# A recurrent layer's preparation in another order, with three pieces of arithmetic moved or dropped

## The diff under test

It is all in `rwkv_prepare`. ScalarE squares k with k_k as scale and also makes kk from it, and makes the factor of the final k, 1 + (a - 1) k_a, as one scaled and biased pass over a, with 1 - k_a in a new small tile `edge`. On VectorE the final k is then one product. The dot products and bonuses no longer stand in the last loop; they go first, and TensorE takes them in turn with the norm sums. W gets a column of ones ahead of each 64, so that the exclusive decay is W read one column back: `dcs`, Wp and their exponential are gone. `wc` comes from an exponential on ScalarE. The b products follow each key product. The sample decay is one exponential for all chunks, and the transpose sets stand between the broadcasts of the norms. The names below are those of the quoted kernel; `edge` is new, `norms`, `dots` and `decays` are helper functions that hold the instructions named in them.

The exponentials of the second chunk stand behind four sample copies. The diff, cut to its core:

```diff
@@ -995,17 +996,24 @@
...
-        dcs = [sb(f"dcs{u}", [P, SEQ]) for u in range(2)]
-        W, Wp, iW = ([sb(f"{n}{u}", [P, SEQ]) for u in range(2)] for n in ("W", "Wp", "iW"))
+        W = [sb(f"W{u}", [P, N, CH + 1]) for u in range(2)]
+        iW = [sb(f"iW{u}", [P, SEQ]) for u in range(2)]
...
+        edge = sb("edge", [P, KC])
...
+
+        def at(n, c=1):
+            return sg[n].sem, sg[n].at(c)
+
+        def chunks(x):
+            return x.rearrange("p (n i) -> p n i", i=CH)
...
@@ -1014,9 +1022,9 @@
-            for n, i in enumerate((R, V, K, KK, W_, B)):
+            for n, i in enumerate((R, V, W_, K, KK, B)):
@@ -1030,151 +1038,168 @@
...
+            def norms(c):
+                pe.wait_ge(*at("kksq_ready", c + 1))
...
+            def dots(c):
+                pe.wait_ge(*at("rk_ready", c + 1))
+                if c >= 2:
+                    pe.wait_ge(*at("bonus_ready", c - 1))
+                for half in range(2):
+                    mm = pe.matmul(dot[c % 2][:, half, 0:HALF], blk[:, :], rk[c % 2][:, half * HALF:(half + 1) * HALF],
+                                   start=True, stop=True)
+                mm.then_inc(sg["dot_ready"].sem, 1)
+            turn(pe, r, pt)
+            pe.wait_ge(const_in.sem, const_in.at(64))
+            for c in range(KC + 1):
+                if c < KC:
+                    norms(c)
+                if c:
+                    dots(c - 1)
+                if c == 4:
+                    pe.wait_ge(tok_ready.sem, tok_ready.at(1))
+                    turn(pe, v, pt)
+            pe.wait_ge(*at("inv_ready"))
...
+                if c < 2:
+                    pe.wait_ge(*at("bonus_ready", KC - 1 + c))
+                else:
+                    pe.wait_ge(*at("kkn_ready", c - 1))
...
+                if c == 2:
+                    pe.wait_ge(tok_ready.sem, tok_ready.at(2))
+                    pe.wait_ge(*at("decay_ready"))
+                    turn(pe, s, pt)
+                if c == 5:
+                    pe.wait_ge(tok_ready.sem, tok_ready.at(3))
+                    turn(pe, k, pt)
+            pe.wait_ge(*at("kkn_ready", KC))
...
+            turn(pe, kk, pt)
+            pe.wait_ge(*at("b_final", KC))
...
+            def decays(c):
+                u = c % 2
+                act.wait_ge(*at("cs_ready", c + 1))
+                if c >= 2:
+                    act.wait_ge(*at("exp_used", c - 1))
+                act.activation(W[u][:, :, 1:CH + 1], chunks(cs[u][:, :]), ACT.Exp, scale=-DECAY)
+                act.activation(iW[u][:, :], cs[u][:, :], ACT.Exp, scale=DECAY)
+                act.activation(wc[:, c, :].rearrange("p (n o) -> p n o", o=1), chunks(cs[u][:, :])[:, :, CH - 1:CH], ACT.Exp,
+                               scale=-DECAY).then_inc(sg["exp_ready"].sem, 1)
+            for c in range(KC):
+                if c >= 2:
+                    act.wait_ge(*at("nsum_ready", c - 1))
+                act.activation(sq[c % 2][:, :], k[:, c, :], ACT.Square, scale=par[:, MIX.index("k_k"), c:c + 1]
+                               ).then_inc(sg["kksq_ready"].sem, 1)
+                act.activation(kk[:, c, :], k[:, c, :], ACT.Identity, scale=par[:, MIX.index("k_k"), c:c + 1])
+                if c == 0:
+                    act.wait_ge(*at("edge_ready"))
+                if c >= 2:
+                    act.wait_ge(*at("k_final", c - 1))
+                act.activation(tmp[c % 2][:, :], a[:, c, :], ACT.Identity, bias=edge[:, c:c + 1],
+                               scale=par[:, MIX.index("k_a"), c:c + 1]).then_inc(sg["t_ready"].sem, 1)
+                if c == 1:
+                    token_rows(0, R, pt)
+            act.wait_ge(*at("nsum_ready", KC))
+            act.activation(halves(inv[:, :]), nsum[:, :, 0:HALF], ACT.Sqrt).then_inc(sg["norm_ready"].sem, 1)
...
+            act.activation(s[:, :, SEQ:T], s[:, :, SEQ:T], ACT.Exp, scale=-DECAY).then_inc(sg["decay_ready"].sem, 1)
+            decays(0)
+            token_rows(2, W_, pt)
+            token_rows(3, K, pt)
+            token_rows(4, KK, pt)
...
+            for c in range(1, KC):
+                decays(c)
...
+            dve.tensor_scalar(edge[:, :], par[:, MIX.index("k_a"), :], -1.0, 1.0, ALU.mult, ALU.add
+                              ).then_inc(sg["edge_ready"].sem, 1)
+            for u in range(2):
+                dve.memset(W[u][:, :, 0:1], 1.0)
+            def final(c):
+                dve.wait_ge(*at("t_ready", c + 1))
+                dve.tensor_tensor(k[:, c, :], k[:, c, :], tmp[c % 2][:, :], ALU.mult).then_inc(sg["k_final"].sem, 1)
+                dve.wait_ge(*at("k_final", c + 1))
+                if c >= 2:
+                    dve.wait_ge(*at("dot_ready", c - 1))
+                dve.scalar_tensor_tensor(out=rk[c % 2][:, :], in0=r[:, c, :], scalar=par[:, MIX.index("r_k"), c:c + 1],
+                                         in1=k[:, c, :], op0=ALU.mult, op1=ALU.mult).then_inc(sg["rk_ready"].sem, 1)
+            def bonuses(c):
+                dve.wait_ge(*at("dot_ready", c + 1))
+                dve.tensor_tensor(halves(bonus[:, c, :]), dot[c % 2][:, :, 0:HALF], halves(v[:, c, :]), ALU.mult
+                                  ).then_inc(sg["bonus_ready"].sem, 1)
+            def sums(c):
+                if c >= 2:
+                    dve.wait_ge(*at("exp_ready", c - 1))
+                dve.tensor_tensor_scan(out=cs[c % 2][:, :], data0=reset[:, :], data1=s[:, c, 0:SEQ], initial=0.0,
+                                       op0=ALU.mult, op1=ALU.add).then_inc(sg["cs_ready"].sem, 1)
...
+                final(c)
+                if c:
+                    bonuses(c - 1)
+            bonuses(KC - 1)
+            dve.wait_ge(*at("norm_ready"))
...
+            dve.wait_ge(const_in.sem, const_in.at(64))
+            sums(0)
+            sums(1)
...
+                dve.wait_ge(*at("bc_ready", c + 1))
...
+                dve.wait_ge(*at("kkn_ready", c + 1))
+                dve.tensor_tensor(a[:, c, :], a[:, c, :], kk[:, c, :], ALU.mult).then_inc(sg["b_final"].sem, 1)
+            dve.wait_ge(*at("b_final", KC))
...
+                if 1 <= c and c + 1 < KC:
...
+                dve.wait_ge(*at("exp_ready", c + 1))
+                for x, f in ((kk, W[u][:, :, 0:CH]), (r, W[u][:, :, 1:CH + 1]), (a, chunks(iW[u][:, :])),
+                             (k, chunks(iW[u][:, :]))):
+                    ins = dve.tensor_tensor(chunks(x[:, c, 0:SEQ]), chunks(x[:, c, 0:SEQ]), f, ALU.mult)
...
+        sg[n].close(KC)
+    for n in once:
+        sg[n].close(1)
...
```

More of the change, by code:

```diff
@@ L1050, in _ @@
                 mm.then_inc(sg["bc_ready"].sem, 1)
[L1051 to L1057, removed]
-                pe.wait_ge(sg["rk_ready"].sem, sg["rk_ready"].at(c + 1))
-                if c >= 2:
-                    pe.wait_ge(sg["bonus_ready"].sem, sg["bonus_ready"].at(c - 1))
-                for half in range(2):
-                    mm = pe.matmul(dot[c % 2][:, half, 0:HALF], blk[:, :], rk[c % 2][:, half * HALF:(half + 1) * HALF],
-                                   start=True, stop=True)
-                mm.then_inc(sg["dot_ready"].sem, 1)
+                if c == 2:
[6 more added lines that the diff above has]
+            pe.wait_ge(*at("kkn_ready", KC))
             pe.wait_ge(tok_ready.sem, tok_ready.at(4))
-            pe.wait_ge(sg["exp_ready"].sem, sg["exp_ready"].at(KC))
-            turn(pe, s, pt)
-            pe.wait_ge(sg["norm_ready"].sem, sg["norm_ready"].at(1))
-            pe.wait_ge(b_final.sem, b_final.at(KC))
+            turn(pe, kk, pt)
+            pe.wait_ge(*at("b_final", KC))
             turn(pe, a, nsum)
@@ L1074, in _ @@
         def _(act):
-            for c in range(KC):
-                act.wait_ge(sg["kk_ready"].sem, sg["kk_ready"].at(c + 1))
-                if c >= 2:
-                    act.wait_ge(sg["nsum_ready"].sem, sg["nsum_ready"].at(c - 1))
-                act.activation(sq[c % 2][:, :], kk[:, c, :], ACT.Square).then_inc(sg["kksq_ready"].sem, 1)
-            act.wait_ge(sg["nsum_ready"].sem, sg["nsum_ready"].at(KC))
-            act.activation(halves(inv[:, :]), nsum[:, :, 0:HALF], ACT.Sqrt).then_inc(sg["norm_ready"].sem, 1)
             def token_rows(n, i, src):
@@ L1087, in token_rows @@
                                ).then_inc(tok_ready.sem, 1)
-            token_rows(0, R, pt)
-            token_rows(1, V, pt)
-            for c in range(KC):
-                u = c % 2
-                if c == 2:
-                    token_rows(2, K, pt)
-                    token_rows(3, KK, pt)
-                act.wait_ge(sg["cs_ready"].sem, sg["cs_ready"].at(c + 1))
-                act.wait_ge(sg["dcs_ready"].sem, sg["dcs_ready"].at(c + 1))
-                if c >= 2:
-                    act.wait_ge(sg["exp_used"].sem, sg["exp_used"].at(c - 1))
-                act.activation(W[u][:, :], cs[u][:, :], ACT.Exp, scale=-DECAY)
-                act.activation(iW[u][:, :], cs[u][:, :], ACT.Exp, scale=DECAY)
```

(10 more changed lines are left out.)

60 lines of the change are left out of this document (6 added, 54 removed).

## What the kernel has to compute

```python
    kk = heads(k * k_k)
    kk = kk / jnp.maximum(jnp.sqrt(jnp.sum(kk * kk, axis=-1, keepdims=True)), 1e-12)
    k = heads(k * (1.0 + (a - 1.0) * k_a))
    a = heads(a)

    def step(S, inp):
        r_t, w_t, k_t, v_t, kk_t, a_t = inp
        sa = jnp.einsum('bhij,bhj->bhi', S, -kk_t)
        S = S * w_t[:, :, None, :] + sa[..., None] * (kk_t * a_t)[:, :, None, :] + v_t[..., None] * k_t[:, :, None, :]
        return S, jnp.einsum('bhij,bhj->bhi', S, r_t)
    ...
    y = layernorm_f32(y, ln_w.reshape(RWKV_HEADS, RWKV_HEAD), ln_b.reshape(RWKV_HEADS, RWKV_HEAD), GN_EPS)
    y = y + jnp.sum(r * k * r_k, axis=-1, keepdims=True) * v
```

## Baseline

| | |
|---|---|
| median of 3 runs | 4130.17 us (4124.85 to 4137.03) |
| the profiled execution | 4119.6 us |
| its span | 4117.9 us |
| TensorE busy | 3768.2 us, 92% |
| VectorE busy | 1668.7 us, 41% |
| ScalarE busy | 1112.8 us, 27% |
| GpSimd busy | 923.0 us, 22% |
| mean granted clock of TensorE | 0.939 of full |

### One profiled run, no edit

How to read it: one execution, slowest core, us unless ns; L and a number is a source line. 1 busy time by engine, 2 the same in 40 slices (tenths; PEclk the granted TensorE clock), 3 DMA queues, 4 the chain that set the end, 5 groups by cost and what they waited for, 6 DMA issues and landing times. The chain is left out here.

```text
span 4117.9 us, 83196 instructions
## 1 busy us (share of the span) xinstructions
PE 3768.2 (92%) x33908; PEld 3320.6 (81%) x33908; DVE 1668.7 (41%) x2522; ACT 1112.8 (27%) x1929; POOL 923.0 (22%) x763
## 2 busy tenths in 40 slices
PE   8889998799979959889999888999898999969999
PEld 7745886799978739869999848999886478759999
DVE  3686002433231265444332596332357810034332
ACT  3454111222210222222221243221235521112221
POOL 0335001243210005213331002332032420014320
PEclk9889998899989969879999998999998999979999
DMA  4411656322222110012222302223342045552232
GB/s 139 139 63 33 198 186 223 118 92 90 96 70 77 51 49 4 24 68 87 91 95 84 88 27 63 92 91 101 109 143 88 1 152 188 200 176 93 91 100 84
DMA packets 172594, 407.98 MB, mean 99 GB/s; under 512 B 38714, under 2 KB 88989, under 8 KB 171205
## 3 DMA queue, kind: packets, MB, share of 16 engines
q1 hardware_dynamic: 156548, 387.18, 28.5%
q0 software_dynamic: 4672, 10.08, 0.8%
q10 hardware_dynamic: 11136, 7.34, 0.7%
HBM read 387.89 MB, written 33.39 MB: 102 GB/s over the span
## 5 line engine op out<-in xcount | busy, mean ns | idle before, releaser
L273 PE MATMUL acc<-h_lo,nso_w_hi 128*128 128x260 f32 x1408 | 399.0, 283 | 0.0
L273 PE MATMUL acc<-h_hi,nso_w_lo 128*128 128x260 f32 x1408 | 397.8, 283 | 0.0
L273 PE MATMUL acc<-h_hi,nso_w_hi 128*128 128x260 f32 x1408 | 397.4, 282 | 0.0
L250 ACT ACTIVATE nso_w_hi<-nso_w_raw 128x1024 fp32r<-128x1024 f32 (+1 forms) x136 | 154.4, 1135 | 567.2 <-PE acc L273 564.4
L255 DVE TENSOR_TENSOR nso_w_lo<-nso_w_raw,nso_w_hi 128x1024 fp32r<-128x1024 f32 (+1 forms) x136 | 206.9, 1521 | 210.7 <-ACT nso_w_hi L250 209.7
L273 PE MATMUL acc<-h_hi,conv_w_lo 128*128 128x260 f32 x960 | 272.1, 283 | 13.2 <-DVE conv_w_lo L255 13.1
L273 PE MATMUL acc<-h_lo,conv_w_hi 128*128 128x260 f32 x960 | 272.9, 284 | 0.0
L273 PE MATMUL acc<-h_hi,conv_w_hi 128*128 128x260 f32 x960 | 271.7, 283 | 0.0
L273 PEld LDWEIGHTS acc<-h_hi,nso_w_lo 128*128 128x128 f32 x1408 | 265.8, 189 | 0.4 <-DVE h_lo L569 0.3
L273 PEld LDWEIGHTS acc<-h_hi,nso_w_hi 128*128 128x128 f32 x1408 | 265.4, 188 | 0.0
L273 PEld LDWEIGHTS acc<-h_lo,nso_w_hi 128*128 128x128 f32 x1408 | 264.5, 188 | 0.1
(11 more groups left out here) (509 smaller groups left out, 9774.9 us busy)
## 6 DMA issues: line engine op xcount, KB each, us to landing
slab<-in_cache_kT SPq DMA_DIRECT2D x128, 384.0 KB, 3.8
pages<-in_cache_kT SPq DMA_DIRECT2D x128, 384.0 KB, 3.8
nso_w_raw<-in_w_gu SPq DMA_DIRECT2D x88, 512.0 KB, 3.4
nso_w_raw<-in_w_down SPq DMA_DIRECT2D x32, 704.0 KB, 4.0
rwf_w_raw<-in_w_gu SPq DMA_DIRECT2D x44, 512.0 KB, 3.5
conv_w_raw<-in_w_gu SPq DMA_DIRECT2D x44, 512.0 KB, 3.4
out_win_sample<-in_cache_win SPq DMA_DIRECT2D x2, 8176.0 KB
slab<-in_cache_v SPq DMA_DIRECT2D x96, 128.0 KB, 2.9
```

The costliest lines, as they stand in the source:

```text
L250: act.activation(self.hi[u][:, 0:kn, 0:width], self.raw[u][:, 0:kn, 0:width], ACT.Copy).then_inc(self.hi_ready.sem, 1)
L273: mm = pe.matmul(out[:, a, 0:HALF], w[u][:, k, :], h[:, k0 + k, cols], start=(first and k == 0 and i == 0), stop=(last and k == kn - 1 and ...
```

## A guess before measuring

VectorE was taken to pace the preparation stage, with a store tail behind it. Its end 10.8 us earlier and 6.3 of tail make 17 us less, from the median of 4130.17 to 4113 us; range 4104 to 4125.

## Timing with the edit

| | before | after |
|---|---|---|
| median | 4126.65 us (4124.71 to 4137.03, 6 runs) | 4108.19 us (4104.47 to 4110.50, 6 runs) |
| the profiled execution | 4119.6 us | 4109.12 us |
| its span, mean granted clock | 4117.9 us, 0.939 | 4107.5 us, 0.942 |
| stage: first matmul to the next stage's first | 93.30 us | 75.92 us |

The account below looks back on a forecast made before the run.

Parts of the forecast that it names:

- stall behind the third scan: Last loop: VectorE stands still 1.5 us because chunk 1's exponentials queue behind the sample copies on ScalarE.
- a pass: One chunk's round of VectorE's last loop: 3.67 us instead of 6.49, 2.82 less.
- Phase 1: Stage start to inverse norms, dot products and bonuses now first: VectorE paces at 2.02 us a round, inverse 8.1 us later.
- unknown price: ScalarE's square with a scale pointer: between 0.63 and 0.80 us, taken as 0.63; at most 0.5 us at stake.
- Phase 2: Key multiplications: TensorE bounds at low clock, eight pairs at 1.72 us and two transpose sets at 1.87, 17.5 us.
- Phase 3: Decay products and scans to VectorE's end: at 1504.9 instead of 1515.7, 10.8 us earlier, with a 1.5 us stall.
- rival (c): Products reading at a distance of 65 run at the scan's rate: 10 us lost, 7 less than before; chance 0.05.
- The tail: VectorE's end to the next stage: sample stores out early leave only barrier and start, 1.2 us; 6.3 us gained.
- rival (a): Key multiplications: the clock rises, TensorE needs 8.8 us and VectorE bounds; 23 us less than before; chance 0.10.
- (b): Stretch up to the inverse norms: clock stays low because TensorE has gaps; 10.8 us lost, 6 less than before; chance 0.10.
- (d): Next stage's start is held by something other than the stores, so 6.3 us stay; 11 less than before; chance 0.08.
- (e): Before the inverse norms, overlap is lost at low clock: rounds of 5.9 us, 10 us slower than before; chance 0.03.

Follow-up runs that it names:

- `keys_on_vector`: Changed kernel with the scaled key and the factor of the final k made on VectorE again; stage 81.33 us against 75.92.
- `dots_last`: Changed kernel with the products of r, k and r_k, their head sums and the bonuses back in the last loop; stage 87.86 us against 75.92.
- `samples_last`: Changed kernel with the sample sets of the decay and of b transposed, copied and stored at the end again; stage 75.56 us against 75.92.
- `full_height`: Changed kernel with the inverse-norm broadcast over 128 rows, 112 of them zero, instead of 16; stage 67.90 us, 8.0 less than the changed kernel.

## Afterwards

### Why the prediction held, and where it did not

| after the stage's start | forecast | measured |
|---|---|---|
| inverse ready | 27.6 | 27.4 |
| first product with the decays | 46.6 | 47.4 |
| VectorE's end | 75.0 | 75.0 |
| next stage's first matmul | 76.2 | 75.9 |
| stall behind the third scan | 1.5 | 1.46 |
| a pass | 3.67 | 3.52 |

**Phase 1** ends where it was forecast, but by two misses that cancel. The first bonus starts 8.5 us after the stage's start instead of 9.8. Of that, 0.4 is that the constants landed earlier; the rest is the clock, which was up by 1440, 3.3 us behind the first norm sum, where I had taken the 5.8 of the earlier trace rows. From the first bonus to the last are then 14.5 us instead of 13.2: one round waits 0.83 for the transposes of v, which the forecast's rounds do not hold, and the last bonus is 0.2 later than worked out. The pace itself was right. VectorE sets it with 2.05 for 2.02, and `keys_on_vector` shows that it does: 1.0 us more work in a round lengthens the round by 1.0. The unknown price was at its lower end: ScalarE's pass with one scale pointer starts 0.62 ahead of the next (1433.34, 1433.96), the one with two 0.71 (1433.96, 1434.67). The Trainium skill (ScalarE: Activation LUTs, What ACT_TABLE_LOAD costs) says that each such operand adds about 93 ns; the 0.09 between the two agrees.

**Phase 2** takes 20.0 us instead of 19.0 and so ends 0.8 late. The pairs cost 1.73 as forecast. Two terms were short. A transpose set adds 2.09 from key product to key product (3.82 less 1.73), not 1.87. And the first key product starts 2.13 behind the first product of its pair, not 1.72.

**Phase 3** gives the 0.8 back. I took the scan at its 1.25 of the earlier trace rows, where the subtraction behind it waits for its result; with no reader behind it, it costs 1.13. Five of them and the first make 0.7. That VectorE's end agrees to a tenth is therefore luck: the misses of phases 2 and 3 cancel, as those inside phase 1 do. Products that read at a distance of 65 start 0.60 apart, so rival (c) is out.

**The tail** is the step whose reason was wrong. Its size was right (7.5 before, 0.95 now, 1.2 forecast). But I named sample rows that leave ScalarE late, and not the last bonus store, behind which all six stand in SyncE's queue. With the rows early and the bonuses late the tail is 7.43 (`dots_last`): SyncE issues six stores at 0.53 each behind the one that waits for the last bonus, then 2.7 for the last to land. With the bonuses early and two rows late it is 4.2 (`samples_last`). With both early it is 0.95. So both had to move: to move the rows alone, which is all that the prediction's reason asks for, would have left the tail as long as it was.

**The clock.** In phase 2 the row decided rightly against rival (a): 0.50 throughout, with the transposes in between. The Trainium skill (TensorE: Matmul & The Clock Gate, Part 1) says that sustained activity releases the clock. Of the 128-row broadcast the traces agree; of the 16-row one they do not, busy for 16.00 of 16.00 us at 0.50. At the start of the phase the clock falls with either height, in the changed kernel from 1.00 (1456 to 1460) and in `full_height` to 0.50 from 1456 to 1459; only with 128 rows does it come back. The runs show that the height of the operands makes this difference; why, they do not show. Rivals (b), (d) and (e) are out by the same timelines: the clock rose at 1439 to 1440, the tail went, and once the clock is up no round takes more than 2.05 but one, which waits 0.83 for the transposes of v.

**What each piece is worth.** Undone one at a time: dot products first 11.9 (6.5 of it tail, of which 3.7 come back by the order of the stores alone), scaled keys on ScalarE 5.4, decay by reading one column back 5.3, samples in the middle -0.4. These sum to 22.2, more than the 17.4, because each was undone with the others in place, and the b products under the broadcasts and `wc` on ScalarE were not undone at all. What the change pays in return, the later inverse and two transpose sets in phase 2, is not separated by these runs but for the sets and the stall (5.5).

**The forecast time** of 4113 is 5 us above the median. Some 1.5 of it is the size of the gain (18.5 for 17); the rest is that I started from the median of the three runs shown, 4130.17, where six give 4126.65.

### What to carry to other kernels

When the end of a stage lies behind its last compute instruction, read the store queue in order and ask which of its entries waits: small stores that are ready go ahead of the one that is not. Move work into a stretch that another engine paces (here the b products and the scans under a slow broadcast), but only work that does not use the pacing engine itself; the transposes belonged behind it. Where TensorE paces at its lower clock level with operands a few rows high, try the same columns with zero rows added, and give each wait only the transfer it needs.

### What the runs showed that I had not expected

- Busy 16-row products left the granted clock at 0.50 for 16 us and more, and the same columns over 128 mostly zero rows, with the same result, had it at 0.81 by the fourth microsecond and at 1.00 behind: 8.0 us.
- A scan costs VectorE 0.12 more when the next instruction waits for its result (1.25 for 1.13).
- Six small stores cost 3.2 us of issue on SyncE, more than the 2.7 us in which the last of them lands.
- One shared semaphore for four constants held the first norm sum for 2.17 us where its own constant would have held it for 0.23.
